# Adding up the second norm's squares on another engine, and moving one weight split, in a one-layer decoder step

## The chip, the core and the metric

The kernel runs on one core of a Trainium2 chip. Five engines work side by side, each through its own list of instructions, and wait for one another by semaphores: TensorE (PE in the profile; PEld is its weight load), VectorE (DVE), ScalarE (ACT), GpSimd (POOL) and SyncE (SP), which issues most DMAs. The metric is the time of one execution on the device in microseconds, as the median of the runs.

## The reference, cut to what matters

The program is one layer of a decoder for 512 prompt rows and 32 sample rows (544 together), width 1024: a first norm and a combined projection, two kinds of attention, a gated merge, an output projection that is added to x, a second norm, and a gated feed-forward of hidden width 2816. The change lies between the output projection and the first hidden blocks:

```python
def rmsnorm(x, g):
    y = xf * lax.rsqrt(jnp.mean(xf * xf, axis=-1, keepdims=True) + RMS_EPS)
    return (y * g).astype(x.dtype)

h = x + m @ w_out
u = rmsnorm(h, norm2_g)
return h + (jax.nn.silu(u @ w_gate) * (u @ w_up)) @ w_down
```

## The kernel before, in words

**Layout.** From the merge on, features lie on the 128 partitions and the 544 rows along the free axis, in two halves of 272 columns. xT holds h as 8 blocks of 128 features. A weight arrives by DMA as a chunk of 128x1024 fp32 (for a feature block of outputs) in a ring WR of 4 raw slots.

**Split products.** Every fp32 operand of these products is cut into a high part (a cast to fp32r on ScalarE, w_hi for weights, L655) and a low part (whole minus high on VectorE, w_lo, L984). Both lie in a ring WS of only two slots. One product is 48 matmuls of 272 columns: 2 halves, 3 pairs of parts, 8 blocks (halves, L1231). Chunks are counted through: 24 to 31 are w_out, from 32 on w_gate and w_up take turns, so that 32 and 33 are gate and up of hidden block 0, and 34 and 35 those of block 1. w_hi(c) waits until product c-2 has ended (prod_ps), since that one used the same slot of WS.

**Output projection.** TensorE runs out_proj(0) to out_proj(7). After product m, VectorE adds it to block m of xT (L1162), ScalarE makes the high part of u times the norm's gain (L803) and then the square of the block (L806) into one of two buffers sq2, and VectorE makes the low part of u (L1165). Each engine meanwhile splits the next weight. The mean over features goes across partitions, so TensorE does it: mean_of(k) multiplies the squares of block k by a constant matrix mean1 in two fp32 matmuls (L1608) and accumulates in banks 6 and 7. mean_of(m-2) stands behind out_proj(m); mean_of(6) and mean_of(7) come after the last product.

**Into the feed-forward.** up_first (L1600) is the first gate product, block by block as u comes; its last block stands behind mean_of(7). The norm's scale is applied after the products, so TensorE needs no scale to go on. ScalarE takes the square roots (stds, L545), VectorE the reciprocal (L1169). VectorE's hidden(m) then scales the gate product (L1178), waits for ScalarE's sigmoid (L824), multiplies (L1185), scales the up product (L1189), multiplies (L1193), and makes the low part of the hidden block (L1195) behind ScalarE's high part (L831). The splits of later weights stand inside that sequence, by hand: in hidden(0) and silu(0) that of chunk 35 at the end. up(m, s) is the gate and the up product of hidden block m; from block 2 on they run in a loop, with two sets of four banks.

**GpSimd.** Its last work before the change is L537, the scaling of 16 blocks zg of 128x544 by the first norm's scale, during and after the sample attention.

Of the kernel before, what the change touches and what calls it, by code (L numbers as in the profile page):

```python
# [16 lines left out]
T = TP + TS  # L17
# [29 lines left out]
def program(nc, x_prompt, x_sample, cache_k, cache_v, cache_lf, state_k, state_v, page_table, norm1_g, w_in, b_f,  # L47
# [6 lines left out]
    with ctx:  # L54
# [3 lines left out]
        def sem(name):  # L58
            return ctx.enter_context(nc.semaphore(name))
# [128 lines left out]
        sg = put([2, T], Z + 32128)  # L188
        tmpH = put([T], Z + 33216)
        gr = put([2, T], GRat)  # L190
        WSD = put_r("wd_split", [2, 2, KD * 128], Z)
# [64 lines left out]
        fT_ps, fT_ok, wfg_ok, pad_ok, zn_ok = sem("fT_in_psum"), sem("fT_copied"), sem("wf_scaled"), sem("eps_and_pads_laid"), sem("gate_normed")  # L256
        sq2_ok, sq2_used, std2_ok, rstd2_ok, u_ok = [sem("n2_" + s) for s in ("squared", "summed", "std", "rstd", "u_ready")]
        z_init = sem("zeroed")
# [191 lines left out]
        def _(pool):  # L450
# [81 lines left out]
            for n in range(16):  # L532
                if GP < n <= GP + DB - 2:
                    pool.wait_ge(nm_ok, 2 * (n - GP) - 1)
                    fox_rows(n - GP + 1)
                pool.wait_ge(g_ok, 2 * n + 2)
                nc.gpsimd.tensor_tensor(zg[:, n, :], zg[:, n, :], rstd, ALU.mult).then_inc(zn_ok, 1)  # L537


        @block.scalar  # L540
        def _(act):
            def stds(used, ok, dst):
                act.wait_ge(used, KT)
                for hf in range(2):
                    nc.scalar.activation(dst[:, hf * HALF:(hf + 1) * HALF], bank[6 + hf][:, 0:HALF], ACT.Sqrt, bias=epsc).then_inc(ok, 1)  # L545
# [254 lines left out]
            for m in range(8):  # L800
# [3 lines left out]
                if m >= 2:  # L804
                    act.wait_ge(sq2_used, m - 1)
                nc.scalar.activation(sq2[:, m % 2], xT[:, m], ACT.Square).then_inc(sq2_ok, 1)  # L806
# [13 lines left out]
            def silu(m, s, first=False, last=False):  # L820
# [10 lines left out]
                nc.scalar.copy(Hhl[:, 0, ds(m, 1)].rearrange("p a n -> p (a n)"), tmpH).then_inc(hh_ok, 1)  # L831
                if not last:
                    w_hi(c + 3, (2 * s + 3) % 4)
            w_hi(34, 2)
            silu(0, 0, first=True)
            silu(1, 1)
# [28 lines left out]
        def _(dve):  # L865
# [302 lines left out]
            dve.wait_ge(std2_ok, 2)  # L1168
            V.reciprocal(std2, std2).then_inc(rstd2_ok, 1)  # L1169
            dve.wait_ge(rstd2_ok, 1)  # L1170

            def hidden(m, s, first=False, last=False):
# [24 lines left out]
                dve.wait_ge(hid_ok, m + 1)  # L1197
                if not last:
                    w_lo(c0 + 3, (2 * s + 3) % 4)
# [23 lines left out]
        def _(pe):  # L1223
# [380 lines left out]

            def mean_of(k):
                pe.wait_ge(sq2_ok, k + 1)
                for hf in range(2):
                    i = mm(bank[6 + hf][:, 0:HALF], mean1, sq2[:, k % 2, hf * HALF:(hf + 1) * HALF], start=(k == 0), stop=(k == KT - 1))  # L1608
                i.then_inc(sq2_used, 1)
            out_proj_first()  # L1610
            for m in range(1, 8):
                out_proj(m, m % 2, m < 2)
                if m >= 2:
                    mean_of(m - 2)
            for k in range(6, 8):
                if k == 7:
                    pe.wait_ge(wl_ok, 32 + 1)
                    up_first(0, 7)
                mean_of(k)

            def up(m, s, first):
# [3 lines left out]
                for k in range(2):  # L1625
                    pe.wait_ge(wl_ok, 32 + 2 * m + k + 1)
                    halves(bank[4 * s + 2 * k:4 * s + 2 * k + 2], ring_w(k), X2, range(KT), prod_ps)
            up_first(7, 8)
            pe.wait_ge(wl_ok, 32 + 2)
            halves(bank[2:4], ring_w(1), X2, range(KT), prod_ps)  # L1630
            pe.wait_ge(std2_ok, 2)
            up(1, 1, True)
# [85 lines left out]
```

## Time and profile before

| | us |
|---|---|
| three runs | 1042.33, 1044.03, 1044.68 |
| median | 1044.03 |
| span of the profiled execution, first to last instruction | 1041.4 |

For the profiled execution only its span is known; the runs were timed on their own. In that span:

| engine | busy us | share |
|---|---|---|
| PE | 1010.5 | 97% |
| DVE | 499.0 | 48% |
| ACT | 371.0 | 36% |
| POOL | 106.3 | 10% |

All times in rows are microseconds from the start of the span, if not marked ns. Busy time of matmuls overlaps, since they are pipelined: a single one shows some 0.29 us, while 48 of them end within 6 us. A list of the chain that ended last gives, for each piece, its start, its length, and the engine and line that it was on. A row of a stretch gives its start and end, its length, then busy us and number of instructions of PE, PEld, DVE, ACT and POOL in that order, the granted TensorE clock as a share of full speed (PEclk), and the DMA engines' mean busy share and rate in GB/s. In a timeline the brackets at the end of a row hold the engine's idle time before it and what ended that. A group of instructions gives, behind its count, busy us and mean ns, and behind the last bar the idle time before them and what ended most of it.

### The profile page before, as it was taken

The numbers are of one execution on the slowest core, as the hardware profiler recorded it, in microseconds if no ns is written. First come the engines' busy times: TensorE is split into PE (matmuls) and PEld (weight loads), VectorE is DVE, ScalarE is ACT, GpSimd is POOL, SyncE is SP. The second block draws the span as 40 slices with busy tenths as digits, with TensorE's granted clock in tenths as the row PEclk, the third lists the DMA queues.
The fourth block names the chain that finished last, engine by engine and source line by source line (L and its number), as shares of the span: only waits on it lengthen the run. The fifth ranks groups of instructions, "written<-read, shape, count | busy, mean of one in ns | idle before, by whom it ended". The sixth has DMA issues, their size and how long they took to land.

```text
span 1041.4 us, 22150 instructions
## 1 busy us (share of the span) xinstructions
PE 1010.5 (97%) x9021; PEld 886.5 (85%) x9021; DVE 499.0 (48%) x1029; ACT 371.0 (36%) x662; POOL 106.3 (10%) x173
## 2 busy tenths in 40 slices
PE   5999999989998999999989999999999999999998
PEld 4677775866776777777789999999999999999997
DVE  4346882366765444434366535545455445422221
ACT  7434451455554333333264333232222222211211
POOL 2320010031006322221010000000000000000000
PEclk8999999999999999999999999999999999999999
DMA  6846795454463999999753422332322231133331
GB/s 224 294 162 246 262 344 196 128 162 161 162 244 108 325 306 315 326 317 334 228 171 101 124 81 62 89 94 81 94 87 81 82 99 40 57 97 96 109 87 33
DMA packets 152880, 172.08 MB, mean 165 GB/s; under 512 B 11601, under 2 KB 116449, under 8 KB 151905
## 3 DMA queue, kind: packets, MB, share of 16 engines
q1 hardware_dynamic: 141712, 149.76, 44.0%
q10 hardware_dynamic: 6112, 15.05, 4.3%
q0 software_dynamic: 4976, 6.17, 1.9%
q8 instruction: 55, 0.90, 0.3%
q14 instruction: 25, 0.20, 0.1%
HBM read 161.73 MB, written 42.63 MB: 196 GB/s over the span
## 4 chain that ended last, share of the span: by engine, by line
PE 86%; DVE 5%; ACT 5%; issue 2%; POOL 1%; DMA 1%; ACTq 0%; SPq 0%; DVEq 0%
PE bank L1231 41%; PE bank L1277 13%; PE bank L1367 6%; PE bank L1453 5%; PE bank L1558 4%; PE bank L1469 3%; ACT buffer L705 3%; PE bank L1507 2%; DVE buffer L1011 2%; PE bank L1486 1%; PE bank L1271 1%; DVE buffer L997 1%; ACT w_split L655 1%; PE bank L1569 1%; PE bank L1608 1%
## 5 line engine op out<-in xcount | busy, mean ns | idle before, releaser
L1231 PE MATMUL bank<-x_split,w_split 128*128 128x272 f32 x2064 | 259.8, 288 | 0.6 <-DVE w_split L984 0.6
L1231 PEld LDWEIGHTS bank<-x_split,w_split 128*128 128x128 f32 x2064 | 259.5, 189 | 0.8 <-DVE w_split L984 0.8
L1277 PE MATMUL bank<-wqkv_split,x_split 128*128 128x512 f32 x576 | 140.7, 402 | 7.3 <-DVE wqkv_split L870 7.3
L1277 PEld LDWEIGHTS bank<-wqkv_split,x_split 128*128 128x128 f32 x576 | 108.7, 191 | 35.1 <-issue 9.9
L1231 PE MATMUL bank<-h_split,wd_split 128*128 128x272 f32 x1056 | 134.1, 288 | 0.0
L1231 PEld LDWEIGHTS bank<-h_split,wd_split 128*128 128x128 f32 x1056 | 132.8, 188 | 0.1
L1367 PE MATMUL bank<-x_split,w_split 128*128 128x272 f32 x720 | 128.7, 307 | 0.0
L984 DVE TENSOR_TENSOR w_split<-buffer,w_split 128x1024 fp32r<-128x1024 f32 x75 | 91.8, 1224 | 63.7 <-ACT w_split L655 61.4
L1367 PEld LDWEIGHTS bank<-x_split,w_split 128*128 128x128 f32 x720 | 97.7, 189 | 18.6 <-issue 16.4
L655 ACT CAST w_split<-buffer 128x1024 fp32r<-128x1024 f32 x75 | 78.4, 1046 | 39.1 <-PE bank L1231 18.3
L870 DVE TENSOR_TENSOR wd_split<-buffer,wd_split 128x1408 fp32r<-128x1408 f32 x16 | 26.0, 1626 | 92.1 <-ACT wd_split L818 92.1
L1453 PE MATMUL bank<-buffer,buffer 128*128 128x128 f32 x416 | 64.5, 281 | 1.0 <-DVE buffer L1035 0.4
L1453 PEld LDWEIGHTS bank<-buffer,buffer 128*128 128x128 f32 x416 | 45.4, 140 | 13.1 <-issue 10.9
L818 ACT CAST wd_split<-buffer 128x1408 fp32r<-128x1408 f32 x16 | 21.9, 1371 | 94.1 <-PE bank L1231 94.1
L831 ACT CAST h_split<-buffer 128x544 f32 (+1 forms) x22 | 14.2, 647 | 114.5 <-DVE buffer L1193 114.5
L733 ACT COPY buffer<-bank 128x512 f32<-128x512 f32 x56 | 32.7, 584 | 60.5 <-PE bank L1453 60.5
L705 ACT ACTIVATE buffer<-buffer,buffer 128x512 f32<-128x512 f32 (+3 forms) x64 | 35.4, 554 | 43.6 <-DVE buffer L1014 43.6
L1231 PE MATMUL bank<-m_split,w_split 128*128 128x272 f32 x336 | 43.9, 290 | 0.0
L1035 DVE COPY buffer<-bank 128x512 f32<-128x512 f32 x48 | 33.1, 689 | 22.3 <-PE bank L1453 21.0
L1231 PEld LDWEIGHTS bank<-m_split,w_split 128*128 128x128 f32 x336 | 42.6, 188 | 0.4
L1558 PE MATMUL bank<-a_split,w_split 128*128 128x272 f32 x336 | 42.3, 287 | 0.0
L1558 PEld LDWEIGHTS bank<-a_split,w_split 128*128 128x128 f32 x336 | 42.2, 189 | 0.0
(206 smaller groups left out, 1141.9 us busy)
## 6 DMA issues: line engine op xcount, KB each, us to landing
buffer<-in_cache_k_fox SPq DMA_DIRECT2D x64, 256.0 KB, 6.5
buffer<-in_cache_v_fox SPq DMA_DIRECT2D x64, 256.0 KB
buffer<-in_w_in SPq DMA_DIRECT2D x12, 1024.0 KB, 6.2
buffer<-in_w_down SPq DMA_DIRECT2D x16, 704.0 KB, 4.7
buffer<-in_w_gate SPq DMA_DIRECT2D x22, 512.0 KB
buffer<-in_w_up SPq DMA_DIRECT2D x22, 512.0 KB
buffer<-in_state_k_dsw SPq DMA_DIRECT2D x40, 256.0 KB, 4.5
buffer<-in_state_v_dsw SPq DMA_DIRECT2D x40, 256.0 KB
```

Of the source, the lines that this page charges most:

```text
L655: nc.scalar.copy(WS[:, s % 2, 0], WR[:, s]).then_inc(wh_ok, 1)
L705: nc.scalar.activation(PP[n % 3][:, j, 0:N], PP[n % 3][:, j, 0:N], ACT.Exp, bias=negm[:, e], accum_out=rs[:, e]).then_inc(p_ok, 1)
L733: nc.scalar.copy(KTs[:, ch % 3], bank[ch % 2][:, :]).then_inc(kt_a, 1)
L870: V.tensor_tensor(dst, whole, part.bitcast(f32), ALU.subtract).then_inc(done, 1)
L984: V.tensor_tensor(WS[:, s % 2, 1], WR[:, s], WS[:, s % 2, 0].bitcast(f32), ALU.subtract).then_inc(wl_ok, 1)
L1035: V.tensor_copy(KTs[:, ch % 3], bank[ch % 2][:, :]).then_inc(kt_v, 1)
L1231: x = mm(banks[hf][:, 0:HALF], w(a, e), src[:, b, k, hf * HALF:(hf + 1) * HALF], start=(first and n == 0 and e == 0), stop=(last and n == ...
L1277: x = mm(bank[t][:, :], x_tile(a, 4 * kh + k, t), WQs[:, kh, b, k, :], start=(kh == 0 and n == 0 and k == 0), stop=(kh == 1 and n == 2 and ...
L1367: x = mm(bank[e][:, 0:HALF], WS[:, s, a, k * 128:(k + 1) * 128], X2[:, b, k, hf * HALF:(hf + 1) * HALF], start=(m % 24 == 0), stop=(m % 24 ...
L1453: x = nc.tensor.transpose(bank[ch % 2][:, c * 128:(c + 1) * 128], rows_[:, c * 128:(c + 1) * 128], ident)
L1469: x = mm(bank[3 + g % 2][32 * c:32 * c + 8, at:at + 128], queries(k, b, c), KTs[:, ch % 3, c * 128:(c + 1) * 128], start=True, stop=True)
L1558: x = mm(bank[4 * s + 2 * k + hf][:, 0:HALF], WS[:, s, a, (4 * k + e) * 128:(4 * k + e + 1) * 128], Ahl[:, b, 4 * k + e, hf * HALF:(hf + 1 ...
```

## The change

- mean_of is gone. GpSimd adds the squares of the eight blocks one after the other into sqsum (at the place that the hidden blocks use later as tmpH): the first add takes blocks 0 and 1, six more take one block each. A new semaphore sq2_acc counts blocks added.
- ScalarE's square of block m waits for sq2_acc, by which the buffer of block m-2 has been added, where it waited for the mean matmuls.
- TensorE runs the eight output products, then up_first as one piece, then mean_square: one pair of matmuls on sqsum, behind a wait for all eight blocks.
- TensorE's wait for the square roots (banks 6 and 7 are used again by product 35) moves from ahead of product 34 to ahead of product 35.
- ScalarE's w_hi(35) moves from the end of silu(0) to right behind w_hi(34); VectorE's w_lo(35) from the end of hidden(0) to right behind the reciprocal.

```diff
--- before.py
+++ after.py
@@ -187,6 +187,7 @@
         Hhl = put_r("h_split", [2, KF, T], Z + 8192)
         sg = put([2, T], Z + 32128)
         tmpH = put([T], Z + 33216)
+        sqsum = put([T], Z + 33216)
         gr = put([2, T], GRat)
         WSD = put_r("wd_split", [2, 2, KD * 128], Z)
         yT = put([2, T], X2at)
@@ -254,7 +255,7 @@
         xT_ps, xT_sb, xs_ps, xs_ok, xsh_ok = sem("xT_in_psum"), sem("xT_ready"), sem("xsT_in_psum"), sem("xsT_scaled"), sem("xs_hi")
         ss_ok, std_ok, rst_ok, dgx_ok, rb_ps, rb_ok, xn_ok = [sem("n1_" + s) for s in ("summed", "std", "rstd", "rstd_diag", "rstd_bc_psum", "rstd_bc", "xn_ready")]
         fT_ps, fT_ok, wfg_ok, pad_ok, zn_ok = sem("fT_in_psum"), sem("fT_copied"), sem("wf_scaled"), sem("eps_and_pads_laid"), sem("gate_normed")
-        sq2_ok, sq2_used, std2_ok, rstd2_ok, u_ok = [sem("n2_" + s) for s in ("squared", "summed", "std", "rstd", "u_ready")]
+        sq2_ok, sq2_acc, sq2_used, std2_ok, rstd2_ok, u_ok = [sem("n2_" + s) for s in ("squared", "added", "summed", "std", "rstd", "u_ready")]
         z_init = sem("zeroed")
         f_ps, lfx_ok, lfe_ok, lf_ok = sem("f_in_psum"), sem("f_biased"), sem("f_act"), sem("logf_ready")
         wq_in = [sem(f"wqkv_in{s}") for s in range(2)]
@@ -535,12 +536,19 @@
                     fox_rows(n - GP + 1)
                 pool.wait_ge(g_ok, 2 * n + 2)
                 nc.gpsimd.tensor_tensor(zg[:, n, :], zg[:, n, :], rstd, ALU.mult).then_inc(zn_ok, 1)
+            for m in range(1, 8):
+                pool.wait_ge(sq2_ok, m + 1)
+                if m == 1:
+                    nc.gpsimd.tensor_tensor(sqsum, sq2[:, 0], sq2[:, 1], ALU.add).then_inc(sq2_acc, 2)
+                    continue
+                pool.wait_ge(sq2_acc, m)
+                nc.gpsimd.tensor_tensor(sqsum, sqsum, sq2[:, m % 2], ALU.add).then_inc(sq2_acc, 1)
 
 
         @block.scalar
         def _(act):
             def stds(used, ok, dst):
-                act.wait_ge(used, KT)
+                act.wait_ge(used, 1)
                 for hf in range(2):
                     nc.scalar.activation(dst[:, hf * HALF:(hf + 1) * HALF], bank[6 + hf][:, 0:HALF], ACT.Sqrt, bias=epsc).then_inc(ok, 1)
 
@@ -802,7 +810,7 @@
                 act.wait_ge(h_ok, m + 1)
                 nc.scalar.activation(X2[:, 0, m], xT[:, m], ACT.Copy, scale=g2[:, m:m + 1]).then_inc(uh_ok, 1)
                 if m >= 2:
-                    act.wait_ge(sq2_used, m - 1)
+                    act.wait_ge(sq2_acc, m - 1)
                 nc.scalar.activation(sq2[:, m % 2], xT[:, m], ACT.Square).then_inc(sq2_ok, 1)
             stds(sq2_used, std2_ok, std2)
 
@@ -829,9 +837,10 @@
                 act.wait_ge(ht_ok, m + 1)
                 act.wait_ge(c_in, 32)
                 nc.scalar.copy(Hhl[:, 0, ds(m, 1)].rearrange("p a n -> p (a n)"), tmpH).then_inc(hh_ok, 1)
-                if not last:
+                if not (first or last):
                     w_hi(c + 3, (2 * s + 3) % 4)
             w_hi(34, 2)
+            w_hi(35, 3)
             silu(0, 0, first=True)
             silu(1, 1)
             with act.Fori(1, KF // 2 - 1) as i:
@@ -1167,6 +1176,7 @@
             w_lo(34, 2)
             dve.wait_ge(std2_ok, 2)
             V.reciprocal(std2, std2).then_inc(rstd2_ok, 1)
+            w_lo(35, 3)
             dve.wait_ge(rstd2_ok, 1)
 
             def hidden(m, s, first=False, last=False):
@@ -1195,7 +1205,7 @@
                 V.tensor_tensor(Hhl[:, 1, ds(m, 1)].rearrange("p a n -> p (a n)"), tmpH,
                                 Hhl[:, 0, ds(m, 1)].rearrange("p a n -> p (a n)").bitcast(f32), ALU.subtract).then_inc(hid_ok, 1)
                 dve.wait_ge(hid_ok, m + 1)
-                if not last:
+                if not (first or last):
                     w_lo(c0 + 3, (2 * s + 3) % 4)
             d_lo = lambda n: lo(WSD[:, n % 2, 1], WDr[:, n % 2].rearrange("p k n -> p (k n)"), WSD[:, n % 2, 0], dh_ok, n + 1, dl_ok)
             hidden(0, 0, first=True)
@@ -1602,21 +1612,17 @@
                         if k == KT - 1:
                             x.then_inc(prod_ps, 1)
 
-            def mean_of(k):
-                pe.wait_ge(sq2_ok, k + 1)
+            def mean_square():
+                pe.wait_ge(sq2_acc, KT)
                 for hf in range(2):
-                    i = mm(bank[6 + hf][:, 0:HALF], mean1, sq2[:, k % 2, hf * HALF:(hf + 1) * HALF], start=(k == 0), stop=(k == KT - 1))
+                    i = mm(bank[6 + hf][:, 0:HALF], mean1, sqsum[:, hf * HALF:(hf + 1) * HALF], start=True, stop=True)
                 i.then_inc(sq2_used, 1)
             out_proj_first()
             for m in range(1, 8):
                 out_proj(m, m % 2, m < 2)
-                if m >= 2:
-                    mean_of(m - 2)
-            for k in range(6, 8):
-                if k == 7:
-                    pe.wait_ge(wl_ok, 32 + 1)
-                    up_first(0, 7)
-                mean_of(k)
+            pe.wait_ge(wl_ok, 32 + 1)
+            up_first(0, 8)
+            mean_square()
 
             def up(m, s, first):
 
@@ -1624,11 +1630,11 @@
                     pe.wait_ge(ht_ok, m - 1)
                 for k in range(2):
                     pe.wait_ge(wl_ok, 32 + 2 * m + k + 1)
+                    if first and k:
+                        pe.wait_ge(std2_ok, 2)
                     halves(bank[4 * s + 2 * k:4 * s + 2 * k + 2], ring_w(k), X2, range(KT), prod_ps)
-            up_first(7, 8)
             pe.wait_ge(wl_ok, 32 + 2)
             halves(bank[2:4], ring_w(1), X2, range(KT), prod_ps)
-            pe.wait_ge(std2_ok, 2)
             up(1, 1, True)
             with pe.Fori(1, KF // 2) as i:
                 for s in range(2):
```

TensorE's list from the last output product to the products of chunks 33 to 35, before (bank is PSUM; m_split holds the merge's parts, x_split those of u, w_split the weights' parts, buffer_122 the squares, buffer_49 the constants):

```order
L1231 MATMUL bank<-m_split,w_split 128x272 x48
L1608 MATMUL bank<-buffer_122,buffer_49 128x272 x2
L1231 MATMUL bank<-m_split,w_split 128x272 x48
L1608 MATMUL bank<-buffer_122,buffer_49 128x272 x4
L1600 MATMUL bank<-x_split,w_split 128x272 x42
L1608 MATMUL bank<-buffer_122,buffer_49 128x272 x2
L1600 MATMUL bank<-x_split,w_split 128x272 x6
L1231 MATMUL bank<-x_split,w_split 128x272 x144
```

The same place now, from the first output product on (buffer_127 is sqsum; halves is at L1241, up_first at L1610, mean_square at L1618):

```order
L1600 MATMUL bank<-m_split,w_split 128x272 x48
L1241 MATMUL bank<-m_split,w_split 128x272 x336
L1610 MATMUL bank<-x_split,w_split 128x272 x48
L1618 MATMUL bank<-buffer_127,buffer_49 128x272 x2
L1241 MATMUL bank<-x_split,w_split 128x272 x144
```

Sixteen mean matmuls in seven places became two in one place, behind the whole first gate product.

VectorE's list from the splits of chunks 33 and 34 to the start of hidden(1), before (buffer_64 is the norm's scale, buffer_107 the raw weights, buffer_125 the sigmoid, buffer_126 tmpH, buffer_127 the scaled gate):

```order
L984 TENSOR_TENSOR w_split<-buffer_107,w_split 128x1024 x2
L1169 RECIPROCAL buffer_64<-buffer_64 128x544
L1178 TENSOR_TENSOR buffer_127<-buffer_64,bank 128x272 x2
L1185 TENSOR_TENSOR buffer_127<-buffer_127,buffer_125 128x544
L1189 TENSOR_TENSOR buffer_126<-buffer_64,bank 128x272 x2
L1193 TENSOR_TENSOR buffer_126<-buffer_126,buffer_127 128x544
L1195 TENSOR_TENSOR h_split<-buffer_126,h_split 128x544
L984 TENSOR_TENSOR w_split<-buffer_107,w_split 128x1024
L1178 TENSOR_TENSOR buffer_127<-buffer_64,bank 128x272 x2
```

The same place now (the scaled gate is buffer_128 here):

```order
L993 TENSOR_TENSOR w_split<-buffer_107,w_split 128x1024 x2
L1178 RECIPROCAL buffer_64<-buffer_64 128x544
L993 TENSOR_TENSOR w_split<-buffer_107,w_split 128x1024
L1188 TENSOR_TENSOR buffer_128<-buffer_64,bank 128x272 x2
L1195 TENSOR_TENSOR buffer_128<-buffer_128,buffer_125 128x544
L1199 TENSOR_TENSOR buffer_126<-buffer_64,bank 128x272 x2
L1203 TENSOR_TENSOR buffer_126<-buffer_126,buffer_128 128x544
L1205 TENSOR_TENSOR h_split<-buffer_126,h_split 128x544
L1188 TENSOR_TENSOR buffer_128<-buffer_64,bank 128x272 x2
```

The low part of chunk 35 has moved from behind the hidden block's last piece to ahead of its first; on ScalarE the high part has moved likewise, ahead of the first sigmoid.

## Rows read from the trace of the kernel before

**Rows 1.** The page: span, engines' busy time, the chain that ended last.

```profile
span 1041.4 us, 22150 instructions
...
PE 1010.5 (97%) x9021; PEld 886.5 (85%) x9021; DVE 499.0 (48%) x1029; ACT 371.0 (36%) x662; POOL 106.3 (10%) x173
...
PE 86%; DVE 5%; ACT 5%; issue 2%; POOL 1%; DMA 1%; ACTq 0%; SPq 0%; DVEq 0%
```

**Rows 2.** Output projection: length, engines' busy us (instructions), PEclk, DMA share, GB/s.

```profile
595.00:630.00 35.00, 35.00 (x267) 34.22 (x265) 13.53 (x20) 11.63 (x15) 0.00 (x0) 1.00 0.25 74
```

**Rows 3.** The chain that ended last: start, length, engine, line, records.

```profile
583.88 12.02 PE bank L1231 x96
595.89 0.92 PE bank L1608 x4
596.81 5.97 PE bank L1231 x48
...
630.41 1.83 PE bank L1608 x8
632.25 5.29 PE bank L1600 x42
637.53 0.93 PE bank L1608 x4
...
651.88 280.71 PE bank L1231 x2232
```

**Rows 4.** Timeline, VectorE and ScalarE in one step of the output projection.

```profile
589.96 1.05 ACT L655 CAST w_split<-buffer 128x1024 fp32r<-128x1024 f32 x1 [1.66 <-PE bank L1231]
591.04 1.23 DVE L984 TENSOR_TENSOR w_split<-buffer,w_split 128x1024 fp32r<-128x1024 f32 x1 [2.47 <-ACT w_split L655]
...
593.65 0.65 ACT L806 ACTIVATE buffer<-buffer 128x544 f32<-128x544 f32 x1
593.78 0.78 DVE L1165 SCALAR_TENSOR_TENSOR x_split<-buffer,buffer,x_split 128x544 fp32r<-128x544 f32 x1 [0.82 <-ACT x_split L803]
```

**Rows 5.** Groups of instructions on GpSimd: count, busy us, mean ns, idle before.

```profile
L537 POOL TENSOR_TENSOR buffer<-buffer,buffer 128x544 f32<-128x544 f32 x16 | 25.2, 1590 | 150.2 <-ACT buffer L684 150.2
```

**Rows 6.** Timeline around GpSimd's last scaling, with VectorE and TensorE beside it.

```profile
527.86 4.18 POOL L537 TENSOR_TENSOR buffer<-buffer,buffer 128x544 f32<-128x544 f32 x1 [14.32 <-ACT buffer L684]
527.88 7.80 PE L1569 MATMUL bank<-a_split,w_split 128*128 128x272 f32 x48 [2.92 <-DVE a_split L870]
...
529.59 1.21 DVE L984 TENSOR_TENSOR w_split<-buffer,w_split 128x1024 fp32r<-128x1024 f32 x1
```

**Rows 7.** Timeline from the last output product to the first loop products.

```profile
630.50 1.05 ACT L655 CAST w_split<-buffer 128x1024 fp32r<-128x1024 f32 x1 [4.66 <-PE bank L1231]
...
632.11 0.64 ACT L806 ACTIVATE buffer<-buffer 128x544 f32<-128x544 f32 x1
...
632.94 1.22 DVE L984 TENSOR_TENSOR w_split<-buffer,w_split 128x1024 fp32r<-128x1024 f32 x1
...
638.49 0.87 ACT L545 ACTIVATE buffer<-bank,buffer 128x272 f32<-128x272 f32 x2 [4.44 <-PE bank L1608]
...
639.04 12.23 PE L1231 MATMUL bank<-x_split,w_split 128*128 128x272 f32 x96
...
645.10 0.79 DVE L1178 TENSOR_TENSOR buffer<-buffer,bank 128x272 f32<-128x272 f32 x2
...
649.58 0.73 DVE L1195 TENSOR_TENSOR h_split<-buffer,h_split 128x544 fp32r<-128x544 f32 x1 [0.71 <-ACT h_split L831]
650.60 1.22 DVE L984 TENSOR_TENSOR w_split<-buffer,w_split 128x1024 fp32r<-128x1024 f32 x1 [0.30 <-ACT w_split L655]
...
651.88 28.37 PE L1231 MATMUL bank<-x_split,w_split 128*128 128x272 f32 x224 [0.61 <-DVE w_split L984]
...
654.18 1.23 DVE L984 TENSOR_TENSOR w_split<-buffer,w_split 128x1024 fp32r<-128x1024 f32 x1 [1.66 <-ACT w_split L655]
```

**Rows 8.** Stretch right after TensorE's wait, columns as in rows 2.

```profile
528.00:530.00 2.00, 2.00 (x10) 2.00 (x11) 2.00 (x4) 1.98 (x2) 2.00 (x1) 0.53 1.02 435
```

## The prediction, made before the changed kernel was run

> **What bounds the kernel now.** I read the page first: TensorE is busy for 97% of the span and holds 86% of the chain that ended last [rows 1]. That share is a mean over stages, so I then went to the stage that the change touches. In the table of stretches the 35 us of the output projection show TensorE busy without a break at the full granted clock, 1.00 (2.4 GHz), VectorE at 13.5 us, ScalarE at 11.6 us and GpSimd at nothing [rows 2]. The chain of work runs over TensorE alone from the first product of that stage to the last squares; it leaves TensorE only for the square root after the second norm and comes back at 651.88, from where 2232 matmuls follow with no other engine between them [rows 3]. So in this stage a microsecond taken from TensorE is a microsecond off the end, as long as nothing that waits on another engine becomes late. I look at times in the order in which TensorE needs them.
>
> **The eight pairs of mean matmuls.** Each call of mean_of is two fp32 matmuls of 272 columns, shown as four records, and the chain charges it 0.92 us [rows 3]. A product of 48 matmuls takes 5.97 us when a pair stands before it, and the 96 matmuls of two products before the first pair take 12.02 us, 6.01 us each [rows 3]. So the pair is plain addition: nothing in the step is hidden behind it, and a step without it already runs at the pace of its own 48 matmuls. The change keeps one pair (0.93 us) and takes away seven: five of 0.92 between the products, and the double pair of 1.83 after the last product [rows 3]. 5 x 0.92 + 1.83 = 6.43 us less work on TensorE.
>
> **Cover in each step.** Shorter steps leave the other engines 5.98 us instead of 6.90. In one step ScalarE starts the high part of the next weight at 589.96, when a product has ended, and VectorE ends its last piece, the low part of u, at 593.78 + 0.78 = 594.56 [rows 4]. That is 4.60 us, so 1.4 us are left in each step. What TensorE needs from it (the weight's low part, ended at 591.04 + 1.23 = 592.27) is ready 2.3 us after the step began and is used a whole product later. Edit costed at nothing; if the cover is gone, the price is the excess over 5.98 us per step.
>
> **The seven adds on GpSimd.** GpSimd has no work left at that point [rows 2]. Its nearest row has the same shape and also two SBUF inputs: 16 multiplies of 128x544, 25.2 us together, one of which took 4.18 [rows 5, 6]; the other fifteen average (25.2 - 4.18) / 15 = 1.40 us. I take 1.40 and keep 1.24 and 4.18 as ends. The long one began at 527.86 while VectorE was subtracting two SBUF operands; VectorE's last such instruction ended at 529.59 + 1.21 = 530.80, and GpSimd ended at 532.04, 1.24 us later [rows 6]: it stood for all of VectorE's work and then ran at its usual length. The Trainium skill, SBUF — State Buffer, section Who interferes with whom, states this as a rule: VectorE with two SBUF inputs and a GpSimd instruction that reads SBUF exclude each other, whoever comes second waits for the whole of the first; the trace agrees by the 1.24 us just named. The Trainium skill, GPSIMD Engine Reference, section 4.1, speaks against the change: it sends elementwise adds to VectorE, as about twice as fast; by it the add would be 0.7 us on VectorE, and the sum would be the same, since neither engine's add lies on the path.
>
> For six of the adds a whole step is there. The seventh counts. In the times of before (everything shifts by 4.60 us up to there, which I leave out) the last product ends at 630.41 [rows 3], the last square at 632.11 + 0.64 = 632.75, and VectorE's next two instructions with two SBUF inputs, the low parts of u and of a weight, fill the time to 632.94 + 1.22 = 634.16 [rows 7]. The add ends at 634.15 if it goes first and at 634.16 + 1.40 = 635.56 if it stands behind VectorE. TensorE runs the first gate product meanwhile, now in one piece: 48 matmuls, 5.29 x 48/42 = 6.05 us [rows 3], so it reaches the mean pair at 636.46. The add is 0.9 to 2.3 us early. Only with 4.18 us does it come late, at 632.75 + 4.18 = 636.93, by 0.5 us. If the add goes first instead, the low part of weight 33 slips by 1.4 us to 635.6 and is not needed before 637.4. I put both at nothing, and 0.5 us into the range.
>
> ScalarE's square of block m now waits for the add of block m-2 in place of the mean matmuls; behind that wait stand the next weight's high part and, through it, VectorE. The add has had more than four microseconds by then: nothing.
>
> **The split of the fourth up weight.** The label counts from the first weight after the output projection: weights 32 to 35 are gate 0, up 0, gate 1, up 1. Before, TensorE starts the products of 33 and 34 at 639.04 and stands 0.61 us before that of 35 [rows 7], because the high and low part of weight 35 come at the end of the first hidden block (low part 650.60 + 1.22 = 651.82; TensorE starts at 651.88). Now these two casts stand ahead of that block's scaling. The high part must wait until the product of 33 has released its half of the ring; call that moment E. It follows at E + 0.1 (630.50 after 630.41 shows the hand-over [rows 3, 7]), the low part 1.08 us after it (591.04 - 589.96 [rows 4]), at E + 1.2, ended by E + 2.4. TensorE needs it at E + 5.98. So the wait of 0.61 us goes.
>
> What is late next? The move holds up VectorE: hidden block 0, from its scaling to its low part, 645.10 to 649.58 + 0.73 = 650.31 [rows 7], stood ahead of weight 35's low part, beside TensorE's products; now its 5.21 us stand behind it. From the start of that low part to the end of weight 36's low part it was 654.18 + 1.23 - 650.60 = 4.81 us [rows 7]; with the block in between it is 10.0 us, to E + 1.2 + 10.0 = E + 11.2, while TensorE asks for weight 36 at E + 2 x 5.98 = E + 11.96. It is on time by 0.8 us. From then on the loop is in the order of before, whose casts TensorE does not wait for [rows 3]. The square root starts when the pair has ended, now at 636.46 + 0.93 = 637.39, so E is 637.39 + 5.98 = 643.37; from its start at 638.49 VectorE took 645.10 - 638.49 = 6.61 us to have the reciprocal behind it [rows 7], which now gives 644.0, before E + 1.2 = 644.6. The ring's DMA loads follow the casts, far ahead of use.
>
> **Sum.** 6.43 + 0.61 = 7.04 us. The profiled execution's span is 1041.4 us [rows 1]; less 7.0 it is 1034.4. The median of the three runs, 1044.03, lies 2.6 us above that span; I take the same distance: **1037.0 us**.
>
> **Rivals.** (1) *The wait comes back one product later.* The 0.8 us before weight 36 are what is left of a chain of 11.2 us over eight hand-overs, on the two engines that the move makes wait. If each step is a tenth longer than in the rows, the chain is 12.3 us and TensorE waits 0.35 us; at a fifth, 13.4 us and 1.5 us. With the 0.5 us before the mean pair, up to 2 us of the gain go: 1037.4 to 1039.0. For it: thin cover, and a GpSimd add that may hold VectorE. Against it: every piece is a row measured at the same place.
>
> (2) *No change.* The seven adds run one after the other, and the last gates TensorE. They can begin at 593.65 + 0.65 = 594.30 [rows 4], and TensorE arrives at 636.46 - 4.60 = 631.86: 37.56 us for seven, 5.37 us each. Should an add take 6.1 to 6.6 us, 7 x 6.37 - 37.56 = 7.0 us of waiting eat the whole gain: 1044. Against it: 1.40 as the usual row and 4.18 as the longest [rows 5, 6].
>
> (3) *Slower.* The same place and mechanism, from 6.7 us for an add on (7 x 6.7 - 37.56 = 9.3, over the gain by more than 2.1). At 7 us: 11.4 us of waiting, 4.4 us net, 1048.4. TensorE's clock would add to it: in this trace it stood 2.92 us before 527.88 and the granted clock was then 0.53 (the 1.2 GHz level is 0.5) in the next stretch of 2 us [rows 6, 8]. VectorE's instructions with two SBUF inputs would have to hold GpSimd off for most of each step; they fill about 1.23 + 0.78 = 2.0 us of one [rows 4].
>
> **How the numbers follow.** Forecast 0.77, rival 1 0.15, rival 2 0.05, rival 3 0.03. A measurement here tells about 0.2%, 2.1 us, from no change. Forecast and rival 1 are both faster by more: 0.92; within 0.2%: 0.05; slower: 0.03. The range covers the first two: the three runs of before spread from 1042.33 to 1044.68, so medians may differ by some 1.5 us for no reason of the kernel's; below, 1037.0 less 2.2 gives 1034.8; above, 1037.0 plus the 2 us of rival 1 and part of that spread gives 1039.5.
>
> **What would show it.** Right: one pair of mean matmuls after an unbroken run of product matmuls; steps of 5.98 us; seven GpSimd adds of 1.2 to 1.5 us, the last over before the pair; no TensorE wait at the products of 35 and 36; the first loop product 7.0 us earlier than 657.86 (651.88 + 5.98), the rest merely shifted. Wrong: TensorE waiting for GpSimd at the pair (adds mis-sized), or for VectorE at weight 36 (hand-overs mis-sized), or steps longer than 6 us (GpSimd's adds holding VectorE's instructions), or a granted clock under 1.00 in the stage.

## The result, and the profile after

The changed kernel takes 1034.58 us (median of 4 runs, 1033.36 to 1034.9) against 1044.28 us for the kernel before on the same footing (4 runs, 1042.33 to 1044.68): a ratio of 0.9901, 95% interval 0.9886 to 0.9916. It is faster, as forecast, but by 9.7 us instead of 7.0, and 0.2 us below the range.

The page of the changed kernel, as [rows 1]:

```profile
span 1031.7 us, 22108 instructions
...
PE 1000.9 (97%) x8993; PEld 877.4 (85%) x8993; DVE 501.9 (49%) x1029; ACT 371.0 (36%) x662; POOL 116.2 (11%) x180
...
PE 87%; ACT 5%; DVE 5%; issue 2%; POOL 1%; DMA 1%; ACTq 0%; SPq 0%; DVEq 0%
```

The span fell from 1041.4 to 1031.7 us. GpSimd's busy time rose by 9.9 us, and TensorE holds 87% of the chain instead of 86%. The chain that ended last, as [rows 3]:

```profile
584.12 42.15 PE bank L1241 x336
626.27 6.04 PE bank L1610 x48
632.31 0.92 PE bank L1618 x4
633.22 289.67 PE bank L1241 x2328
```

The seven output products behind the first are one piece of 42.15 us, 6.02 us each; the first gate product follows in 6.04, the one pair in 0.92, and then 2328 matmuls (the 2232 of before and the 96 of the products of weights 33 and 34) without a wait. Counted from the start of output product 0, at 577.83 before and 578.07 now:

| from output product 0 | before | after | less by |
|---|---|---|---|
| to the product of weight 33 | 61.38 | 55.15 | 6.23 |
| products of 33 and 34, with the wait behind them | 12.67 | 11.93 | 0.74 |
| 2232 matmuls from weight 35 on | 280.71 | 277.74 | 2.97 |

(Before, product 33 begins at 637.53 + 0.93 + 6 x 0.125 = 639.21 [rows 3]; 277.74 is 289.67 less 96 matmuls at 124.3 ns.) These are 9.94 us; the stretch began 0.24 us later. The third line was in no step of the prediction.

Of its 2232 matmuls 1968 are the products of weights 35 to 75. The chain runs on without a break into the 264 matmuls of the first two down products, and these take the same time in both kernels, before and after:

```profile
899.32 33.27 PE L1231 MATMUL bank<-h_split,wd_split 128*128 128x272 f32 x264
```

```profile
889.63 33.26 PE L1241 MATMUL bank<-h_split,wd_split 128*128 128x272 f32 x264
```

So the difference lies in the 1968 alone. It shows in the stretches too. Here is the kernel before from 700 to 800 us, columns as in rows 2:

```profile
700.00:800.00 100.00, 100.00 (x798) 100.00 (x797) 50.26 (x75) 27.22 (x34) 0.00 (x0) 1.00 0.30 89
```

and the changed kernel:

```profile
595.00:630.00 35.00, 35.00 (x280) 35.00 (x280) 17.39 (x24) 15.19 (x19) 9.43 (x7) 1.00 0.28 82
700.00:800.00 100.00, 100.00 (x806) 100.00 (x805) 51.37 (x75) 27.15 (x34) 0.00 (x0) 1.00 0.29 84
```

In 100 us of the same loop there are 806 matmuls instead of 798. In both TensorE is busy throughout, nothing is waited for, and the granted clock is 1.00. The matmuls simply follow one another 1% faster: by the starts in the trace every 124.3 ns on average instead of 125.7. For 1968 matmuls that is 2.7 us; the other 0.2 to 0.3 us of the third line are the restart behind the wait of before, where the second matmul begins 229 ns after the first. The difference is in some of the intervals: from 660 to 880 us none of the 1770 intervals between starts in the changed kernel is longer than 128 ns, while in the kernel before 372 of 1750 are 130 to 133 ns.

The steps that the prediction timed, in the timeline of the changed kernel:

```profile
594.69 1.36 POOL L542 TENSOR_TENSOR buffer<-buffer 128x544 f32<-128x544 f32 x1 [60.93 <-ACT buffer L814]
...
628.69 1.41 POOL L545 TENSOR_TENSOR buffer<-buffer,buffer 128x544 f32<-128x544 f32 x1 [4.61 <-ACT buffer L814]
628.80 2.39 DVE L993 TENSOR_TENSOR w_split<-buffer,w_split 128x1024 fp32r<-128x1024 f32 x1
...
632.14 1.08 PE L1618 MATMUL bank<-buffer,buffer 128*128 128x272 f32 x4
...
639.28 1.05 ACT L663 CAST w_split<-buffer 128x1024 fp32r<-128x1024 f32 x1 [4.22 <-PE bank L1241]
...
640.37 1.23 DVE L993 TENSOR_TENSOR w_split<-buffer,w_split 128x1024 fp32r<-128x1024 f32 x1 [0.59 <-ACT w_split L663]
...
649.19 1.23 DVE L993 TENSOR_TENSOR w_split<-buffer,w_split 128x1024 fp32r<-128x1024 f32 x1 [1.66 <-ACT w_split L663]
```

The first add takes 1.36 us, the last ends at 628.69 + 1.41 = 630.10, 2.0 us before the pair. The low part of weight 35 ends at 641.60, the low part of weight 36 at 649.19 + 1.23 = 650.42; the product of 36 begins at about 633.22 + 3 x 5.97 = 651.1.

### The profile page after: what moved, and what is told of

It is laid out like the page before. It is cut to its first block, busy times and chain, and to the rows that moved or that the text cites. A ratio compares the mean times of both kernels' runs of the same rounds, so it can differ in the third digit from the quotient of the medians.

```text
span 1031.7 us, 22108 instructions
## 1 busy us (share of the span) xinstructions
PE 1000.9 (97%) x8993; PEld 877.4 (85%) x8993; DVE 501.9 (49%) x1029; ACT 371.0 (36%) x662; POOL 116.2 (11%) x180
## 4 chain that ended last, share of the span: by engine, by line
PE 87%; ACT 5%; DVE 5%; issue 2%; POOL 1%; DMA 1%; ACTq 0%; SPq 0%; DVEq 0%
PE bank L1241 42%; PE bank L1287 14%; PE bank L1377 6%; PE bank L1463 5%; PE bank L1568 4%; PE bank L1479 3%; ACT buffer L713 3%; PE bank L1517 2%; DVE buffer L1020 2%; PE bank L1496 1%; PE bank L1281 1%; DVE buffer L1006 1%; PE bank L1405 1%; PE bank L1330 1%; PE bank L1359 1%
## 5 line engine op out<-in xcount | busy, mean ns | idle before, releaser
L1241 PE MATMUL bank<-x_split,w_split 128*128 128x272 f32 x2064 | 256.9, 287 | 0.0
L1241 PEld LDWEIGHTS bank<-x_split,w_split 128*128 128x128 f32 x2064 | 256.7, 188 | 0.1
L1241 PE MATMUL bank<-h_split,wd_split 128*128 128x272 f32 x1056 | 134.1, 288 | 0.0
L1241 PEld LDWEIGHTS bank<-h_split,wd_split 128*128 128x128 f32 x1056 | 132.8, 188 | 0.1
L993 DVE TENSOR_TENSOR w_split<-buffer,w_split 128x1024 fp32r<-128x1024 f32 x75 | 94.5, 1259 | 58.9 <-ACT w_split L663 56.6
L1044 DVE COPY buffer<-bank 128x512 f32<-128x512 f32 x48 | 33.1, 689 | 22.3 <-PE bank L1463 21.0
L1241 PE MATMUL bank<-m_split,w_split 128*128 128x272 f32 x336 | 42.3, 287 | 0.0
L1479 PE MATMUL bank<-buffer,buffer 128*8 128x128 f32 x832 | 42.1, 274 | 0.2 <-DVE buffer L1047 0.2
L538 POOL TENSOR_TENSOR buffer<-buffer,buffer 128x544 f32<-128x544 f32 x16 | 25.2, 1590 | 151.5 <-ACT buffer L692 151.5
```

Source lines behind the costliest of these rows:

```text
L993: V.tensor_tensor(WS[:, s % 2, 1], WR[:, s], WS[:, s % 2, 0].bitcast(f32), ALU.subtract).then_inc(wl_ok, 1)
L1044: V.tensor_copy(KTs[:, ch % 3], bank[ch % 2][:, :]).then_inc(kt_v, 1)
L1241: x = mm(banks[hf][:, 0:HALF], w(a, e), src[:, b, k, hf * HALF:(hf + 1) * HALF], start=(first and n == 0 and e == 0), stop=(last and n == ...
L1479: x = mm(bank[3 + g % 2][32 * c:32 * c + 8, at:at + 128], queries(k, b, c), KTs[:, ch % 3, c * 128:(c + 1) * 128], start=True, stop=True)
```

## The experiments

The loop is from here on the whole run of matmuls behind the pair, the 264 of the down products included, and its pace is that of the weights' products in it. The first question was which part of the change gives the quicker pace. Two candidates do not touch TensorE's list (the moved split, GpSimd's adds), two do (fewer instructions ahead of the loop, a pair directly ahead of the run of products). Four kernels, each one edit away from the kernel before or from the changed one.

**One: only the pair's place, in the changed kernel.**

```diff
-            up_first(0, 8)
-            mean_square()
+            up_first(0, 7)
+            mean_square()
+            up_first(7, 8)
```

> The changed kernel with one edit on TensorE: the single mean pair stands ahead of the last block of the first gate product, where the last pair stood before, instead of behind the whole product. Same instructions, same count ahead of the loop. In the changed kernel the loop's matmuls come every 124.3 ns, in the kernel before every 125.7 ns, 2232 of them, 3.0 us. Theory ENTRY (the pace is set by what TensorE ran just ahead of the run of products; directly behind an fp32 pair it is the quicker one): the loop falls back to 125.7 ns, time 1037.6 us (3.0 over the changed kernel's 1034.6). Theory PLACE (the pace comes from where the loop stands in TensorE's program, moved by 14 matmuls fewer): 124.3 ns stays, 1034.6 us.

1037.54 us (4 runs). The chain:

```profile
633.21 0.92 PE bank L1618 x4
634.13 0.75 PE bank L1610 x6
634.88 292.54 PE bank L1241 x2328
```

The same 2328 matmuls now take 292.54 us, 2.87 more than in the changed kernel: 2064 products at 1.4 ns each. (The 2232 of the expectation are too many by the down products.) The split is moved, GpSimd adds, the instructions are the same in number, and the slower pace is there all the same: none of these three candidates is enough. PLACE in its simple form falls.

**Two: only the pair's place, in the kernel before.**

```diff
-                    up_first(0, 7)
+                    up_first(0, 8)
                 mean_of(k)
...
-            up_first(7, 8)
```

> The kernel before with one edit on TensorE: its last mean pair stands behind the whole first gate product instead of ahead of its last block. All eight pairs stay, GpSimd adds nothing. The square roots come 0.75 us later, so the wait at the product of weight 35 grows from 0.6 to 1.4 us. Theory ENTRY: the loop's matmuls come every 124.3 ns, 3.0 us less, with the longer wait 2.2 us less in all: about 1042.0 us against 1044.3. Theory PLACE: 125.7 ns stays and the wait adds 0.75: about 1045.0 us. A wait of 1.4 us that sets the pace back would also leave 1045.0, with a quick stretch between the pair and the wait.

1045.72 us (10 runs); ratio to before 1.0011, interval 0.9998 to 1.0024. The timeline of TensorE:

```profile
641.52 1.08 PE L1608 MATMUL bank<-buffer,buffer 128*128 128x272 f32 x4
642.23 12.30 PE L1231 MATMUL bank<-x_split,w_split 128*128 128x272 f32 x96
655.97 14.21 PE L1231 MATMUL bank<-x_split,w_split 128*128 128x272 f32 x111 [1.44 <-DVE w_split L984]
```

The wait at the product of weight 35 has grown from 0.61 to 1.44 us. Between the pair and the wait the matmuls' starts are 124.3 ns apart; behind it 2232 need 280.74 us, as in the kernel before (280.71 [rows 3]). So the quicker pace was there and was gone behind the wait; the fifth experiment shows that it stays when the wait goes.

**Three and four: only the split moved; only the split put back.** The edits are the two moves of the diff above, alone on the kernel before and taken back in the changed one.

```diff
             w_hi(34, 2)
+            w_hi(35, 3)
...
             V.reciprocal(std2, std2).then_inc(rstd2_ok, 1)
+            w_lo(35, 3)
```

> The kernel before with only the split of weight 35 moved ahead of the first hidden block, on ScalarE and VectorE. TensorE's list is unchanged. Theory ENTRY and theory PLACE: the wait of 0.6 us at the product of weight 35 goes, the loop stays at 125.7 ns, about 1043.7 us. Theory SPLIT (the loop's pace comes from where the casts stand beside the products): 124.3 ns, about 1040.6 us.

> The changed kernel with only the split of weight 35 put back to the end of the first hidden block. Theory ENTRY and theory PLACE: a wait of about 0.6 to 1.4 us at the product of weight 35, the loop at 124.3 ns, 1035.2 to 1036.0 us. Theory SPLIT: the loop at 125.7 ns as well, about 1038.5 us. If a wait of TensorE sets the pace anew, the loop may be at 125.7 from product 35 on, the same 1038.5.

The split alone on the kernel before: 1043.63 us (10 runs), ratio 0.9993, interval 0.9978 to 1.0008, which does not tell it from no change. No wait is left, and the chain has the slower pace:

```profile
640.52 292.54 PE bank L1233 x2328
```

The changed kernel with the split back: 1039.21 us (6 runs), ratio to before 0.9954, interval 0.9938 to 0.9970. TensorE's timeline:

```profile
631.25 1.08 PE L1616 MATMUL bank<-buffer,buffer 128*128 128x272 f32 x4
631.96 12.30 PE L1239 MATMUL bank<-x_split,w_split 128*128 128x272 f32 x96
645.69 24.53 PE L1239 MATMUL bank<-x_split,w_split 128*128 128x272 f32 x193 [1.43 <-DVE w_split L992]
```

and the chain from there:

```profile
645.69 280.74 PE bank L1239 x2232
```

Again the wait, 1.43 us, and behind it the slower pace. SPLIT as a cause by itself is out by the third kernel, and the last case named for the fourth, a wait that sets the pace back, is what happened: TensorE's list is that of the changed kernel, and a wait is all that is added to it. By the medians the two parts of the change are worth 0.7 us (split, within the noise) and 5.1 us (adds and one pair) alone; together 9.7. The rest, 3.9 us, is theirs only together: the pair behind the whole gate product makes the wait longer (by 0.8 us) and brings the quicker pace, and the split takes the wait away and so keeps that pace.

**Five: both on the kernel before, all eight pairs kept.**

> The kernel before with two edits: its last mean pair behind the whole first gate product, and the split of weight 35 moved ahead of the first hidden block. All eight pairs stay on TensorE and GpSimd adds nothing. Theory ENTRY AND WAIT (a run of products directly behind an fp32 pair goes at 124.3 ns per matmul, and keeps that until TensorE next waits, after which it is 125.7): no wait is left, so the loop is at 124.3 ns: 3.0 us for the pace and 0.6 for the wait, about 1040.6 us against 1044.3. Rival (the quicker pace needs the shorter list of the changed kernel, or GpSimd's adds): 125.7 ns, about 1043.7.

1040.53 us (10 runs), ratio 0.9965, interval 0.9953 to 0.9977. The chain:

```profile
638.96 0.92 PE bank L1610 x4
639.88 289.68 PE bank L1233 x2328
```

The quicker pace, with the eight pairs and without GpSimd. TensorE's list is that of the second experiment; the wait is gone, and the pace holds. From here to the changed kernel are the seven pairs alone: 1040.53 - 1034.58 = 6.0 us.

**Six to eight: a short fp32 matmul to bring the quicker pace.** Each adds such a line, with a bank that is free there: ahead of merged(1) and output product 1; ahead of each down product; right behind the wait of the fourth kernel.

```diff
+            mm(bank[6][:, 0:8], mean1, mean1[:, 0:8], start=True, stop=True)
```

> The changed kernel with two extra fp32 matmuls of 8 columns, whose results are overwritten unused: one ahead of the seven merge products behind the first, one ahead of output products 1 to 7. Theory ENTRY AND WAIT, if it is the kind of the matmul and not its length that counts: the 336 matmuls of either stretch go from 125.5 to about 124.4 ns, 0.4 us less each, less the tiny matmul's own 0.1 to 0.3. Rival (a full pair is needed): both stretches stay at 125.5.

> The changed kernel with one extra fp32 matmul of 8 columns ahead of each of the eight down products of 132 matmuls, results overwritten unused. Theory ENTRY AND WAIT: the down products go from 125.4 ns per matmul to about 124.3, 1056 x 1.1 = 1.2 us, less 8 x 0.1 to 0.3: between 1 us faster and 1 us slower than the changed kernel, with the quicker pace in the records. Rival (other operands, another pattern): the pace stays at 125.4 and it is 1 to 2 us slower.

> The changed kernel with the split of weight 35 put back, so that TensorE waits 1.6 us at its product, and one extra fp32 matmul of 8 columns right behind that wait, ahead of the product; its result is overwritten unused. Theory ENTRY AND WAIT: the wait stays, but the loop runs at 124.3 ns: 3.0 us less than the 1039.2 of the same kernel without the extra matmul, about 1036.3. Rival (the quicker pace once lost does not come back, or needs a full pair): 125.7 ns and 1039.3.

It does nothing of the kind: the output products took 42.27 us (42.15 in the changed kernel), the down products 16.63 to 16.65 us (16.54 to 16.57), and behind the wait the pace stayed the slower one:

```profile
647.74 280.58 PE bank L1239 x2232
```

The eighth took 1038.86 us (5 runs), the sixth 1032.56 and the seventh 1036.86 in one run each. The 1032.56 is no gain from the added lines: its loop is the changed kernel's (289.67 us) and its two stretches are a little longer, but its output product 0 already began at 576.98 us, 1.1 us earlier; in the other traces of this case it began at 577.2 to 581.8. The seventh breaks the chain ahead of the down products and so shows the 2064 matmuls of weights 33 to 75 alone:

```profile
635.04 256.58 PE bank L1241 x2064
```

These are 124.3 ns each; the 292.54 us of the slower loop, less the 33.09 us of the down products (289.67 - 256.58), give 259.45 us or 125.7 ns.

**Nine and ten: longer ones.** The same way: one of 272 columns ahead of the merge products and two of 128 ahead of the output products; a pair of 272 ahead of the merge products and two of 64 ahead of the output products.

```diff
+            mm(bank[4][:, 0:272], mean1, cp[:, 0:272], start=True, stop=True)
             merged(1, 1, True)
...
             out_proj_first()
+            mm(bank[6][:, 0:128], mean1, cp[:, 0:128], start=True, stop=True)
+            mm(bank[7][:, 0:128], mean1, cp[:, 0:128], start=True, stop=True)
```

> The changed kernel with unused fp32 matmuls added, their results overwritten: one of 272 columns ahead of merge products 1 to 7, two of 128 columns ahead of output products 1 to 7. What is asked is what it takes to set the quicker pace, since two of 272 columns do and one of 8 does not. Theory TIME (the time that the fp32 work holds TensorE counts): the single one of 272 columns, 0.46 us, and the two of 128, 0.43 us, both set it: 336 matmuls each at 124.4 instead of 125.5 ns. Theory COUNT (it takes two fp32 matmuls, whatever their length): the merge products stay at 125.5, the output products go to 124.4. Time of the whole: within 1 us of the changed kernel's either way.

> The changed kernel with unused fp32 matmuls added: a full pair of 272 columns ahead of merge products 1 to 7, two of 64 columns ahead of output products 1 to 7. Theory ENTRY: behind the full pair the 336 merge matmuls come at 124.4 instead of 125.5 ns, 0.4 us less, for a pair of 0.92 us. Theory COUNT: the output products at 124.4 too. Theory TIME: they stay at 125.5, since the two hold TensorE for only 0.2 us.

Merge products took 42.19 and 42.15 us (42.20 in the changed kernel), output products 42.20 and 42.26: nothing, not even for the full pair ahead of the merge. COUNT and TIME fall both, and ENTRY does for that place. The loop stayed quick in both (289.67 us); the times were 1035.01 and 1036.25 in one run each.

**Eleven and twelve: a full unused pair elsewhere.** The eleventh is the first experiment with one more pair behind the gate product, the twelfth the changed kernel with one between output product 0 and the rest.

```diff
+            mm(bank[4][:, 0:272], mean1, cp[:, 0:272], start=True, stop=True)
+            mm(bank[5][:, 0:272], mean1, cp[:, 0:272], start=True, stop=True)
```

(Banks 6 and 7 in the twelfth.)

> The kernel of e1_pair_inside (mean pair ahead of the last block of the first gate product, loop at 125.7 ns, 1037.5 us) with one more fp32 pair of 272 columns behind that product, on constants, its result overwritten unused: 0.92 us of added work. Theory ENTRY AND WAIT: an fp32 pair directly ahead of the products of weights 33 to 75 brings the loop back to 124.3 ns, 3.0 us less for 0.9 us more: about 1035.5 us, added work that makes it faster. Rival (it must be the mean pair, or its place ahead of the square roots): 125.7 ns and 1038.5 us.

> The changed kernel with one unused fp32 pair of 272 columns, on constants, between output product 0 and the run of output products 1 to 7. In the kernel before, output products that stand directly behind a mean pair came at 124.3 ns. Theory ENTRY: all 336 matmuls of the run at 124.4 instead of 125.5 ns. Rival (the pair sets the pace only in some places, as it did nothing ahead of the merge products): 125.5 stays.

Both went against the theory. The eleventh took 1037.75 us (4 runs) with the loop at 292.54 us, a pair directly ahead of it and no wait:

```profile
634.80 292.54 PE bank L1241 x2328
```

The twelfth took 1039.84 us in one run:

```profile
587.98 41.83 PE bank L1241 x336
629.80 6.05 PE bank L1610 x48
635.86 0.92 PE bank L1618 x4
636.77 292.54 PE bank L1241 x2328
```

Here the output products did become quicker, 41.83 us instead of 42.15, and the loop, whose own entry is that of the changed kernel to the instruction, became slower.

**Thirteen to sixteen: chance, or the history.** The changed kernel again; the pair two blocks early; two pairs directly ahead of the loop (the pair of the eleventh, behind mean_square); the twelfth again. The edit of the second:

```diff
-            up_first(0, 8)
+            up_first(0, 6)
             mean_square()
+            up_first(6, 8)
```

> The changed kernel once more, on another chip and execution. Theory FIXED (a kernel has one pace): the loop at 124.3 ns again, about 1034.6 us. Theory CHANCE (each execution falls into one or the other): it may be 125.7 ns and 1037.6 us.

> The changed kernel with the mean pair ahead of the last two blocks of the first gate product, 12 matmuls instead of 6 between it and the product of weight 33. Theory DIRECT (only a pair directly ahead gives the quicker pace): 125.7 ns, about 1037.6 us. Theory HISTORY (the pace hangs on everything since TensorE last waited, the pair only shifts it): either pace, 1034.6 or 1037.6.

> The changed kernel with an unused fp32 pair of 272 columns, on constants, right behind the mean pair, 0.92 us of added work. Theory DIRECT: a pair stands directly ahead of the products, 124.3 ns, about 1035.5 us. Theory HISTORY: the second pair shifts the pattern once more, 125.7 ns and about 1038.5 us are as likely.

> The kernel of e12 once more. Theory FIXED: output products at 124.5 ns and the loop at 125.7 again. Theory CHANCE: the loop may be at 124.3 this time, 3.0 us less.

One run each: 1034.83, 1036.82, 1037.71 and 1040.67 us. The chains of the changed kernel again, of the pair two blocks early, and of two pairs, in that order:

```profile
634.70 289.68 PE bank L1241 x2328
```

```profile
634.27 0.92 PE bank L1618 x4
635.19 1.50 PE bank L1610 x12
636.69 289.67 PE bank L1241 x2328
```

```profile
634.63 292.54 PE bank L1241 x2328
```

and of the twelfth again:

```profile
588.80 41.83 PE bank L1241 x336
...
637.60 292.54 PE bank L1241 x2328
```

Nothing speaks for CHANCE: both kernels that were traced twice repeat their own pace to 0.01 us, in the loop and, for the twelfth, in the output products, and the five runs of the changed kernel (1033.36 to 1034.9 us) hold none that is 3 us longer. DIRECT falls from both sides: 12 matmuls between pair and products still give 289.67 us, and a second pair directly ahead gives 292.54. HISTORY is left: what TensorE ran before the pair counts as well as the pair, as the twelfth shows. But HISTORY allowed either pace in each case, so it foretells none.

**What is settled and what is open.** Settled: the loop has two paces, 289.67 and 292.54 us for 2328 matmuls, and nothing between in eleven kernels without a wait there; in all four kernels with a wait the slower one stood behind it, and in the two pairs of kernels with the same list on TensorE (the second and fifth, the fourth and the changed kernel) the one without the wait has the quicker pace; the two kernels traced twice kept their pace; and the changed kernel is 2.7 us faster than the 7.04 us of the prediction's sum because it has the quicker one. Open: why a given list of instructions ends up in the one or the other. The trace shows the engine's instructions and no cause below them. No kernel tried beats the changed one by a difference that rows explain.

## Why the prediction was right or wrong

*The bound.* TensorE's own time was the limit of this stage, as argued: what was taken from its list came off the end.

*The sum up to the loop, 7.04 us.* Measured 6.23 + 0.74 = 6.97 to the product of weight 35. Two small misses cancel in it, by luck: the pairs gave 0.20 less than 6.43, and the second line of the table gave 0.13 more than 0.61, which is what the quicker pace saves on 96 matmuls.

*The seven pairs, 6.43 us.* Measured 6.23 to the product of weight 33. The difference of 0.2 is in the output products: before, the five that stood behind a pair took 5.97 us (the first [rows 3]) to 5.99; now the seven take 6.02 each. The prediction had the 6.01 of two products without a pair before it, took it for the same pace as 5.97, and passed over a sign in its rows that the pace of a product is not fixed.

*Cover in each step.* Right. The output products run as one piece; no wait in them. The steps are 6.02 us, over the 6 us that the prediction named as a sign of GpSimd holding VectorE up; since TensorE waits for nothing there, the sign came without that cause.

*The adds.* Right: 1.36 to 1.42 us against 1.40, the last one 2.0 us early against 0.9 to 2.3. Of the two orders at the last add, GpSimd's came first: VectorE's low part of weight 33 stands beside it and takes 2.39 us instead of 1.22 (628.80; likewise at the sixth add, at 622.77). The Trainium skill, SBUF — State Buffer, section Who interferes with whom, says that the second of two such instructions waits for the whole of the first, and the trace agrees: 2.39 - 1.22 = 1.17 us, against the 630.10 - 628.80 = 1.30 us of the add that were left. As costed, nothing waited for it. The row of 4.18 us behind the prediction's upper end shows more than one such wait: there GpSimd stood from 527.86 on through the rest of a run of nine subtractions of VectorE and then the one of L984 [rows 6].

```profile
524.44 5.23 DVE L870 TENSOR_TENSOR a_split<-buffer,a_split 128x512 fp32r<-128x512 f32 x9
```

*The split, 0.61 us.* Right in its own term: no wait is left, and weight 36 was in time by 0.7 us against 0.8. Its value was larger than that, since a wait there would have cost the loop some 3 us more (the fourth kernel).

*The step that failed* is the sentence that from weight 36 on everything is "in the order of before, whose casts TensorE does not wait for", and with it "the rest merely shifted". The order is the same and nothing is waited for, but the duration of the 2232 matmuls was taken over from the row of before as if it belonged to the instructions; a change of it was put at nothing without a reason. It was 2.97 us less, from 280.71 to 277.74, because the products in it came every 124.3 ns instead of 125.7. That is the whole miss: 6.23 + 0.74 + 2.97 - 0.24 = 9.7. Which edits bring that pace, the experiments show; why TensorE has two paces stays open. No term of the sum and no rival held a change of a stretch that the change does not touch, and the range was too narrow below by just that.

*The rivals.* None came. The wait did not return at weight 36, and the adds were a quarter of the 5.4 us from which they would have gated.

## What to carry to other kernels

Taking cross-partition sums off the limiting engine by first adding up on an idle one was worth the removed instructions' chain time, 6.2 us here, and could be read off the chain row by row. Before a long run of matmuls, do not take its length from the old trace as fixed: a pace that differs by 1% without any idle time is only seen by counting matmuls in a fixed stretch, and over 1968 of them it came to almost half of what the seven removed pairs gave. A short wait ahead of a long run can therefore cost more than its own length, and the value of two edits, one that brings the pace and one that removes the wait, is not the sum of their values alone.

## What the runs showed of the hardware that was not expected

- Two paces of the same matmuls with the clock granted in full: 289.67 to 289.68 us and 292.54 us for 2328, in eleven kernels without a wait; 280.58 to 280.74 us for 2232 behind a wait, where the quicker pace would give 277.74. The 264 of the down products at the end of the run take 33.1 us at either pace.
- Added work that is nowhere near the loop changes the loop: an unused pair some 49 us earlier cost 292.54 - 289.67 = 2.87 us there and gave 0.32 us to the output products.
- A two-input add on GpSimd that began 0.11 us ahead of VectorE's next two-input instruction held it, so that it took 2.39 us instead of 1.22 (628.69 and 628.80); a run of such VectorE instructions had held GpSimd off for 2.9 us in the kernel before (from 527.86 to 530.80 [rows 6]).
